# Weight sums of the last output tiles: adding transfers in place of VectorE

**Profiler page.** How to read it: one execution, slowest core, us unless ns; L and a number is a source line. 1 busy time by engine, 2 the same in 40 slices (tenths; PEclk the granted TensorE clock), 3 DMA queues, 4 the chain that set the end, 5 groups by cost and what they waited for, 6 DMA issues and landing times. The chain is left out here.

```text
span 922.3 us, 16385 instructions
## 1 busy us (share of the span) xinstructions
PE 896.1 (97%) x6253; PEld 838.9 (91%) x6253; DVE 672.6 (73%) x1269; ACT 458.1 (50%) x958; POOL 104.1 (11%) x131
## 2 busy tenths in 40 slices
PE   5999999999999999999999999999999999999988
PEld 4689888778888899999999899999999999999988
DVE  3657898889688754323447878999678889777887
ACT  4663444667676722222226835545454555544543
POOL 0000000000000000000000033201333311233201
PEclk8999999999999999999999999999999999999999
DMA  9854343442445222432213468937999774899746
GB/s 367 339 185 172 139 144 115 159 144 70 136 131 170 70 69 69 171 104 69 69 47 122 153 134 190 188 99 168 193 203 198 177 164 108 182 192 198 170 109 136
DMA packets 49070, 138.88 MB, mean 151 GB/s; under 512 B 5616, under 2 KB 11632, under 8 KB 47712
## 3 DMA queue, kind: packets, MB, share of 16 engines
q1 hardware_dynamic: 31856, 101.33, 33.4%
q0 software_dynamic: 16416, 35.72, 21.7%
q10 hardware_dynamic: 720, 0.77, 0.2%
HBM read 115.26 MB, written 12.19 MB: 138 GB/s over the span
## 5 line engine op out<-in xcount | busy, mean ns | idle before, releaser
L1134 ACT ACTIVATE w_hi<-stage 128x512 fp32r<-128x512 f32 (+1 forms) x186 | 104.8, 607 | 69.7 <-DMA stage<-stage 47.5
L1645 DVE TENSOR_TENSOR w_lo<-stage,w_hi 128x512 fp32r<-128x512 f32 (+1 forms) x186 | 117.1, 668 | 24.5 <-ACT w_hi L1134 24.1
L1227 DVE TENSOR_TENSOR w_lo<-stage,w_hi 128x1024 fp32r<-128x1024 f32 x56 | 68.3, 1222 | 76.2 <-ACT w_hi L768 76.0
L768 ACT ACTIVATE w_hi<-stage 128x1024 fp32r<-128x1024 f32 x56 | 59.1, 1060 | 91.2 <-PE ps L1803 50.9
L2178 PE MATMUL ps<-m_hi,w_hi 128*128 128x320 f32 x304 | 93.9, 309 | 0.0
L2178 PE MATMUL ps<-m_lo,w_hi 128*128 128x320 f32 x304 | 93.9, 309 | 0.0
L2178 PE MATMUL ps<-m_hi,w_lo 128*128 128x320 f32 x304 | 93.9, 309 | 0.0
L2178 PE MATMUL ps<-y_hi,w_hi 128*128 128x320 f32 x264 | 82.2, 312 | 3.5 <-DVE scr L1683 2.1
L2178 PE MATMUL ps<-h_hi,w_hi 128*128 128x320 f32 x272 | 84.0, 309 | 0.0
L2178 PE MATMUL ps<-h_lo,w_hi 128*128 128x320 f32 x272 | 84.0, 309 | 0.0
L2178 PE MATMUL ps<-h_hi,w_lo 128*128 128x320 f32 x272 | 84.0, 309 | 0.0
(11 more groups left out here) (235 smaller groups left out, 2242.2 us busy)
## 6 DMA issues: line engine op xcount, KB each, us to landing
stage<-w_main SPq DMA_DIRECT2D x118, 512.0 KB, 3.9
x<-w_ada SPq DMA_DIRECT2D x23, 512.0 KB, 4.6
stage<-stage POOLq DMA_DIRECT2D x38, 256.0 KB, 5.1
qk<-w_ada SPq DMA_DIRECT2D x7, 1024.0 KB, 12.9
y_t<-scr POOLq DMA_DIRECT2D x22, 320.0 KB, 5.6
scr<-w_main POOLq DMA_DIRECT2D x20, 256.0 KB, 6.3
stage<-w_main POOLq DMA_DIRECT2D x19, 256.0 KB, 7.2
s_second<-w_main POOLq DMA_DIRECT2D x18, 256.0 KB, 6.2
```

Source lines behind the costliest of these rows:

```text
L768: act.activation(w_hi[:, slot, :], stage[:, slot, :], ACT.Copy).then_inc(hi_done, 1)
L1134: act.activation(w_hi[:, slot, at:at + job_half(j) * P], left_stage(op, j), ACT.Copy).then_inc(left_hi[op], 1)
L1227: dve.tensor_tensor(w_lo[:, slot, :], stage[:, slot, :], w_hi[:, slot, :].bitcast(F32), ALU.subtract).then_inc(lo_done, 1)
L1645: dve.tensor_tensor(w_lo[:, slot, w], left_stage(op, j), w_hi[:, slot, w].bitcast(F32), ALU.subtract).then_inc(left_lo[op], 1)
```

**Starting point.**

- median of 3 runs: 924.71 us
- profiled execution, its own time: 924.05 us
- its span: 922.3 us
- PE busy: 896.1 us (97%)
- DVE busy: 672.6 us (73%)
- ACT busy: 458.1 us (50%)
- POOL busy: 104.1 us (11%)
- granted TensorE clock, mean: 0.995

**Computes.**

```python
def swiglu(h, wg, wu, wd):
    return (jax.nn.silu(h @ wg) * (h @ wu)) @ wd

xp = xp + gt2 * swiglu(modulate(rmsnorm(xp, g_ffn[l]), sh2, sc2), w_gate[l], w_up[l], w_down[l])
xs = xs + gt2 * swiglu(modulate(rmsnorm(xs, g_ffn[l]), sh2, sc2), w_gate[l], w_up[l], w_down[l])
```

**Patch.**

`sums_by_vector(j)` says whether VectorE or GpSimd's adding transfers make S1 to S4 of job j. It now answers no for the down jobs of the last part too, so the sums of jobs 28, 29 and 30 are made by transfers. Job 21, the first of the last part, keeps VectorE's sums. All else follows from that answer: the pool's list of transfers, VectorE's list of additions, the semaphores that are waited on.

```diff
 def sums_by_vector(j):
-    return j > 0 and JOBS[j - 1][1] is None
+    part, f, _ = JOBS[j]
+    return j > 0 and JOBS[j - 1][1] is None and not (f is None and part == len(FF_PARTS) - 1)
```

**Predicted.** TensorE was taken as the bound, stopping twice for VectorE's queue. The terms 0.6 + 2.8 us, less a little overlap, made about 3 us slower: 927.6 us, range 923.8 to 931.0.

**After the run.** The kernel now needs 0.6% more time.

The kernel with the change took 929.51 us in the median of 11 runs (926.76 to 935.55), beside 924.18 us for the kernel before (11 runs, 921.96 to 928.77). The ratio is 1.006, with an interval of 1.0042 to 1.0078: slower by 0.6%, or 5.3 us. The profiled execution took 929.59 us with a span of 927.8 us, 5.5 us over that of before.

What follows compares the result with a forecast made beforehand.

Steps and rivals of the forecast that it cites:

- VectorE's additions cost about 2 us: Jobs 27 to 30: with nothing in place of VectorE's twelve additions, TensorE's stops of 1.34 and 0.79 us go, about 2 us off.
- the term of 0.6 us: Job 28: its S4 product starts at about 896 instead of 895.4 us, giving the first gain back within the job.
- 3.8 us at best: Transfers for S2 and S4, one behind the other: each was put at 3.8 us at best.
- 195 GB/s over 30 us: From 885 us on: 5.9 MB of transfers in 30 us, so each takes 5 to 7 us instead of 3.8.
- a stop of 2.8 us: Job 29: S4 is split and ready near 908 us but needed at 905.2, so TensorE stops 2.8 us.
- the first two terms: Jobs 28 and 29: 0.6 us for the later S4 product of job 28 and 2.8 us for job 29's stop.
- Job 30 would follow without another stop: Job 30, behind job 29's stop: it follows without another, so nothing is added to 0.6 + 2.8 us.
- the term of 0 us: Job 30: no further stop, so it adds nothing to the sum of 0.6 + 2.8 us.
- The other side: If transfers keep to 3.8 us, every S4 is ready in time, only the stops vanish: about 923.2 us; chance of faster 0.06.

**Why the prediction was right about the slowing and low in its size.**

The forecast was 927.6 us, 3 us slower, within 923.8 to 931.0; measured were 929.51 us against 924.18, 5.3 us slower (ratio 1.006, interval 1.0042 to 1.0078).

A job makes two output tiles with 63 matmuls of TensorE. S1 to S4 are sums of its weight blocks: S2 is A11 + S1, added once A11 is split into its high and low parts, and S4 is A12 + S2. The times below are counted so that one and the same matmul of job 27 starts at 884.87 us in every trace.

The main cause: with the change the sum S2 of one job and that of the next hang together in a loop, and a round of it is longer than TensorE's 9.2 us per job. S2 lands; ScalarE and VectorE split it, and only behind it in its queue does VectorE form c22 and c21 of the job before; ScalarE scales these and only then splits A11 of the next job; the transfer for the next S2 waits for that split. The rows of the kernel after, with what released each:

```profile
890.97 0.56 DVE L1647 TENSOR_TENSOR w_lo<-stage,w_hi 128x384 fp32r<-128x384 f32 x1 [2.41 <-ACT w_hi L1136]
891.45 0.81 DVE L1693 TENSOR_TENSOR scr<-scr,ps 128x640 f32<-128x640 f32 x1
892.36 0.49 DVE L1700 TENSOR_TENSOR scr<-ps,scr 128x320 f32<-128x320 f32 x1
892.89 1.01 ACT L1165 ACTIVATE scr<-scr,mod 128x128 f32<-128x128 f32 x2 [0.64 <-DVE scr L1700]
893.81 0.96 ACT L1136 ACTIVATE w_hi<-stage 128x384 fp32r<-128x384 f32 x2
894.35 1.03 DVE L1647 TENSOR_TENSOR w_lo<-stage,w_hi 128x384 fp32r<-128x384 f32 x2 [1.03 <-ACT w_hi L1136]
...
907.68 1.03 DVE L1647 TENSOR_TENSOR w_lo<-stage,w_hi 128x384 fp32r<-128x384 f32 x2 [1.03 <-ACT w_hi L1136]
...
909.24 0.86 POOL L720 DMA_DIRECT2D stage<-stage  x1 [0.74 <-issue]
```

It is 4.5 us from S2 of job 28 (890.4) to the end of A11's split for job 29 (894.9; VectorE makes two splits in 1.03 us from 894.35 on, and it is the first), then 3.7 us until the next S2 transfer was issued (898.6) and 5.2 us until it had landed and been taken up (903.7): 13.3 us. Of the 3.7 us GpSimd stood 3.21 us for room in its queue. The next round took 10.9 us: again 4.5 us to the end of A11's split (908.2), 1.0 us to the issue (909.2) and 5.4 us to S2 (914.65). No step of either round waits for TensorE. Fourteen matmuls put into each of the two stops kept TensorE's clock up and moved the end by 0.17 us: TensorE wasn't the pace. With transfers that add other blocks without waiting for S1 and S2, and with the order changed so that A11 is split still later, the rounds took 13.5 and 15.9 us, and the end came 4.6 us later. That the loop sets the pace is read from the traces and borne out by these two runs; a kernel in which the loop is cut alone wasn't run.

The first round is long because the transfer engines are full (0.97 to 1.10 busy in every window of 2 us from 892 to 904 us) and GpSimd's queue with them. With the output additions cut from 640 to 16 columns S2 of job 29 came 3.0 us earlier (0.9 us by its issue, 2.1 us by a shorter transfer) and the last matmul started 3.4 us earlier, while the same cut in the kernel before changed its time by nothing (ratio 0.9999, 0.9977 to 1.002). The rounds were then 10.1 and 10.8 us, still over 9.2, but TensorE, set back in job 28, didn't catch up with them in the two jobs that were left, and stood still in neither. The other 2.0 us come with job 28, where the transfers for S2 (4.5 us) and S4 (3.5 us) stand one behind the other: with that job alone on transfers (a single run) the last matmul started 2.0 us after that of before, and what the small additions leave of the loss is 2.1 us (920.09 against 917.97).

Point by point:

- VectorE's additions cost about 2 us. Right, a little low: with them left out and nothing in their place the kernel took 921.15 us, ratio 0.9969 (0.9949 to 0.9988), 2.6 us in the trace.
- The S4 product of job 28 would start at about 896 instead of 895.4, the term of 0.6 us. Right in the mechanism: it started at 895.52, so the term measured 0.1 us. The transfer for S4 took 3.5 us behind one of 4.5 us for S2. Each had been put at 3.8 us at best; that was the median of two transfers, of 3.0 and 4.6 us, and no best.
- The transfers of jobs 29 and 30 would need nearly all that the engines move, 195 GB/s over 30 us, and take 5 to 7 us. Right in part. From 885 to 915 us the engines moved 165 GB/s and were 0.86 busy, for the last additions came later; but from 892 to 904 us it was 224 GB/s with the engines full. (The twelve transfers counted were twelve, but two of them only load.) The durations were uneven: the transfers for S2 took 5.2 and 5.4 us, those for S4 only 3.0 us, the additions and a load beside them up to 8.1 us.
- S2 of job 29 would land near 901, its S4 split near 908, a stop of 2.8 us. S2 came at 903.7. GpSimd stood 3.21 us before it could issue the transfer, as its queue had no room; with four times the descriptor memory the wait was 0.41 us, but S2 came only 1.6 us earlier, so the full transfer engines were as much at fault. S4 followed faster than forecast, so that its split ended at 908.7, and TensorE, slowed behind its first stop, was ready for the product at 906.4 and not at 905.2. The stop of 2.29 us is near the forecast by errors that cancel, which is luck. The S4 product of job 29 started 4.0 us later than before, where the first two terms give 3.4.
- Job 30 would follow without another stop. This is the step that failed, the term of 0 us behind the 0.6 and the 2.8: between the S4 product of job 29 and the last matmul another 1.55 us were lost. In the trace job 30 does run through, but only because TensorE came to it late: it was running at 1.2 GHz for about ten matmuls behind each stop. When the clock was kept up, job 29 stopped 1.39 us at S2 and job 30 1.60 us at S4. The prediction had priced the stop of each job from the transfers of that job alone, and not followed the loop from S2 of one job to S2 of the next through VectorE's and ScalarE's queues.
- TensorE's granted clock was no term of the sum at all. It fell to 0.50 (1.2 GHz) behind the two stops of 2.29 us, and some 22 matmuls at 0.267 instead of 0.147 us make 2.6 us in the place where they stand. In this kernel they cost nothing beyond the loop, as the run with filled stops shows. With job 28 alone on transfers no loop follows, and the 13 slow matmuls (1.6 us) are most of the 2.0 us; that share is worked out from the trace, not tried.
- The other side, 923.2 us if the transfers keep to 3.8 us, did not come. Even with small additions S2 of job 29 came 10.1 us after that of job 28, and the kernel was slower than before in one set of runs (1.004, 1.0023 to 1.0056) and not told from it in the other (1.0011, 0.9989 to 1.0033).

The Trainium skill says in "DMA: Bandwidth & Descriptors", section "Two DMAs through the same engine are not ordered", that within one queue of one transfer engine the descriptors start in order. One run is in keeping with that, though crowding alone could do the same: with its S4 transfer waiting for no other sum, S4 of job 28 was issued 3.3 us earlier but behind three other transfers, and was split only 0.75 us earlier.

**What to carry to other kernels.**

When work moves from a busy engine to transfers, follow it round once: from the landing through every in-order queue behind it to the issue of the same transfer for the next tile. If the round (here 13.3 and 10.9 us) is longer than the bound engine's step (9.2 us), each tile comes later against that engine than the one before, and once the head start is used up the engine waits. With few tiles the head start can suffice: rounds of 10.1 and 10.8 us made TensorE wait in neither of the last two jobs. And count what else the transfers carry in that stretch: 320 KB additions that cost next to nothing before (0.2 us) cost 3.4 us once sums waited on the same engines and in the same queue.

A slow spell of an engine isn't a cost until it is shown that nothing else would have made it wait.

**What the runs showed of the hardware.**

TensorE's granted clock fell to 0.50 (1.2 GHz) behind stops of 2.29 us and stayed at 1.00 behind stops of 1.34, 1.39 and 1.60 us; with 14 matmuls in the stop it stayed at 1.00. In between it went either way: slow matmuls followed one stop of 1.81 us and none followed one of 1.96 us. Every stop of 2.29 us or more in this last stretch of the traces, up to 5.14 us, was followed by 10 to 19 matmuls that came 0.267 us apart instead of 0.147. That TensorE's own pauses and work decide it agrees with the Trainium skill, "TensorE: Matmul & The Clock Gate", section "What's actually happening", by which the clock is throttled by default and activity releases it.

The runs of one kernel differ with the mean granted clock: in the 11 runs of the change the span was 924.9 to 926.0 us at 0.994, 927.7 to 928.1 us at 0.99 to 0.992, 931.5 us at 0.987 and 933.0 to 933.7 us at 0.985. The ends are 8.8 us apart; 0.9% of 930 us, the difference in clock, is 8.4 us (an estimate). Where in the kernel those slow spells lay was not recorded.

GpSimd can stand still at a transfer although neither a semaphore nor its own work holds it: 3.21 us with 1024 bytes of descriptor memory and the three transfers issued from 891.98 us on ahead of it, 0.41 us with 4096 bytes. With 1024 bytes and output additions of 16 columns it was 1.76 us.
